# Two-layer trunk with expert mixtures: outputs of all experts but the last are gathered early, the last one's are spread by TensorE, and key groups wait for their own block

**Trace summary.** The page is one execution under the profiler, slowest core; times in us unless marked ns, Lnnn a source line. Parts: engine busy times, 40 slices in busy tenths (PEclk is TensorE's granted clock), DMA queues, the critical chain, the costliest instruction groups (busy, mean ns, idle before and its releaser), DMA issues.

```text
span 1741.9 us, 39107 instructions
## 1 busy us (share of the span) xinstructions
PE 1463.7 (84%) x15941; PEld 973.3 (56%) x15942; DVE 606.9 (35%) x1356; ACT 329.6 (19%) x669; POOL 35.0 (2%) x62
## 2 busy tenths in 40 slices
PE   6999999698987989772898979987888899966653
PEld 4888888455554655431787834456455556533331
DVE  5247522422222322214535346744222222211113
ACT  5441312100000000002331334522000000000000
POOL 2100000000000000001000000000000000000001
PEclk9999999799999999976889999999899999988886
DMA  5621225899999999997113122056699998999994
GB/s 195 219 99 49 97 97 226 321 395 423 425 422 423 421 421 417 427 422 285 58 53 109 50 84 85 25 193 266 264 412 423 422 405 322 407 422 423 421 420 158
DMA packets 101155, 488.02 MB, mean 280 GB/s; under 512 B 10656, under 2 KB 22800, under 8 KB 84464
## 3 DMA queue, kind: packets, MB, share of 16 engines
q1 hardware_dynamic: 76544, 457.19, 64.7%
q10 hardware_dynamic: 20528, 17.10, 3.1%
q0 software_dynamic: 4032, 13.01, 2.3%
HBM read 468.61 MB, written 18.64 MB: 280 GB/s over the span
## 4 chain that ended last, share of the span: by engine, by line
issue 46%; PE 26%; DMA 21%; ACTq 3%; DVE 3%; ACT 1%; POOL 1%; SPq 0%; POOLq 0%; DVEq 0%
DMA y_rows<-SCR 12%; DMA EB<-in_m_w 8%; PE ps L1075 7%; PE ps L1077 7%; PE ps L1076 7%; ACTq L582 3%; PE ps L1202 2%; DVE SCR L739 1%; PE ps L1272 1%; DMA EB<-y_rows,pos_i 1%; PE ps L1217 1%; DVE X L873 1%; PE ps L1346 1%; POOL EB L454 1%; PE ps L1184 1%
## 5 line engine op out<-in xcount | busy, mean ns | idle before, releaser
L1202 PE MATMUL ps<-EB,SCR 128*32 128x256 f32 x6016 | 382.8, 411 | 122.8 <-DMA EB<-in_m_w 94.9
L1202 PEld LDWEIGHTS ps<-EB,SCR 128*32 128x32 f32 x6016 | 218.9, 118 | 280.3 <-issue 193.1
L853 DVE TENSOR_TENSOR SCR<-SCR,ps 64x256 f32<-64x256 f32 x94 | 39.7, 423 | 611.3 <-ACT SCR L570 611.3
L1077 PE MATMUL ps<-EB_r 128*128 128x512 f32 x512 | 202.3, 395 | 0.0
L1184 PE MATMUL ps<-H,SCR 128*32 128x256 f32 x3072 | 187.7, 384 | 6.4 <-DVE SCR L784 6.4
L1217 PE MATMUL ps<-EB,SCR 128*32 128x256 f32 x3008 | 184.0, 385 | 2.3 <-issue 0.2
L575 ACT ACTIVATE SCR<-ps 128x256 f32 (+1 forms) x94 | 36.1, 384 | 593.9 <-issue 440.6
L1184 PEld LDWEIGHTS ps<-H,SCR 128*32 128x32 f32 x3072 | 108.4, 111 | 66.4 <-issue 9.3
L1217 PEld LDWEIGHTS ps<-EB,SCR 128*32 128x32 f32 x3008 | 105.4, 110 | 54.9 <-issue 20.2
L1075 PE MATMUL ps<-EB_r,H_r 128*128 128x512 f32 x320 | 129.3, 404 | 1.3 <-DVE EB L890 0.9
L1076 PE MATMUL ps<-EB_r,H_r 128*128 128x512 f32 x320 | 126.9, 396 | 0.0
(11 more groups left out here) (197 smaller groups left out, 1318.9 us busy)
## 6 DMA issues: line engine op xcount, KB each, us to landing
EB<-in_m_w SPq DMA_DIRECT2D x192, 2048.0 KB, 10.1
EB<-in_a_w_in SPq DMA_DIRECT2D x8, 2048.0 KB, 10.7
y_rows<-SCR ACTq DMA_DIRECT2D x376, 32.0 KB, 5.9
EB<-in_a_w_out SPq DMA_DIRECT2D x4, 2048.0 KB, 7.9
EB<-in_kv_w SPq DMA_DIRECT2D x4, 2048.0 KB, 15.3
EB<-in_b_w_qg SPq DMA_DIRECT2D x4, 2048.0 KB, 10.6
y_rows<-X SPq DMA_DIRECT2D x2, 2048.0 KB, 17.4
SCR<-ncum_rows ACTq DMA_DIRECT2D x16, 256.0 KB, 3.7
```

The source lines that it names most:

```text
L853: v.tensor_tensor(hid[0:HALF, :], silu[HALF:P, :], ps[0][HALF:P, 0:CW], ALU.mult).then_inc(m["hid"], 1)
L1077: return mm(o, left[1], right[0], start=False, stop=stop)
L1202: last = mm(ps[0][g * CAP:(g + 1) * CAP, 0:CW], xT[:, k, :], w[:, k, g % 2 * CW:(g % 2 + 1) * CW], start=k == 0, stop=k == KD - 1)
```

**Timings so far.**

| what | value |
|---|---|
| time, median of 3 runs | 1740.22 us (1738.03 to 1741.03) |
| profiled execution: its time, its span | 1743.63 us, 1741.9 us |
| busy: TensorE, VectorE, ScalarE | 84%, 35%, 19% |
| mean granted clock of TensorE | 0.933 |
| layer 0: first and last of the eight gathers begin on GpSimd | 809.25 and 818.40 us |
| layer 1: first and last of the eight gathers | 1719.32 and 1728.37 us |

**Computes.**

```python
def trunk(x):                                  # x: 512 tokens x 1024, float32
    x = x + sgu_mixer(rmsnorm(x))              # layer 0: gated mixer
    x = x + hierarchical_moe(rmsnorm(x), 0)
    k, v, cum = shared_kv(rmsnorm(x))          # keys (normalised by head), values, forget sums
    x = x + forgetting_attention(rmsnorm(x), k, v, cum)
    return x + hierarchical_moe(rmsnorm(x), 1)

def hierarchical_moe(h):                       # 4 groups of 8 experts
    # top-1 group, then the top-2 experts in it, with weights w
    for each token, each of its 2 experts e:
        hid = silu(h @ w1[e]) * (h @ w3[e])    # 1024 -> 512
        out[token] += w * (hid @ w2[e])        # 512 -> 1024
```

**Modification.** The last expert's items are taken out of the common loops. On VectorE a signal is raised as soon as all earlier items' rows are stored, and the gathers start on it; they go to parts of two other weight buffers, and their weights (`w_early`) are zero where a token's expert is the last one. Each late item gets a matrix Sw of routing weights (128 tokens x 32 slots for each of four blocks, repeated four times), which TensorE transposes; sixteen products of its transpose with the item's output spread it over the tokens into eight banks, and VectorE adds these to X. The next late item's steps wait for those additions where they share banks. Rows of `y_rows` from 512 on are filled with finite values at the start (before: from 1024 on), a third fill. In the key projection blocks 2 and 3 are transposed after groups 0 and 1, the third and fourth groups have banks of their own, and the turning of normed heads comes later. Semaphores of the router are shared by the layers.

```diff
-        y_got = EB[2][:, 0:2 * TILE].rearrange("p (i n) -> p i n", i=2 * NT)
+        y_got_at = [EB[0][:, TILE:2 * TILE].rearrange("p (i n) -> p i n", i=NT),
+                    EB[1][:, 2 * TILE:3 * TILE].rearrange("p (i n) -> p i n", i=NT)]
...
+        def head_bank(g):
+
+            return ps[4 + g % 4] if g - G_K in (2, 3) else ps[g % 2]
...
+        def spread_bank(half, g):
+            return ps[((0, 2, 3, 4), (1, 5, 6, 7))[half][g]]
...
-                pool.wait_ge(m["y_complete"], 1)
+                pool.wait_ge(m["y_early"], 1)
...
-                with act.Fori(1, total) as n:
+                with act.Fori(1, late) as n:
                     item_silu(n)
                     store_before(n)
                     item_output(n)
-                store_before(total)
+                store_before(late)
+                with act.Fori(0, n_late) as i:
+                    n = late + i
+                    item_silu(n)
+                    act.wait_ge(m["swT_tr"], i + 1)
+                    a.activation(SwT, ps[5][:, :], ACT.Copy).then_inc(m["swT"], 1)
+                    act.wait_ge(m["down"], n + 1)
+                    a.activation(y_late, ps[4][:, 0:CW], ACT.Copy).then_inc(m["y_out"], 1)
                 if before_end is not None:
                     before_end()
-                act.wait_ge(m["y_stored"], 16 * CG * total + 16 * CG + 1)
-                a.activation(junk[:, 0:1], eps[:, :], ACT.Copy).then_inc(m["y_complete"], 1)
...
+                dve.wait_ge(m["y_stored"], 16 * CG * late + 16 * CG + 1)
+                v.tensor_copy(col[:, 48:56], pos[:, :]).then_inc(m["y_early"], 1)
+                with dve.Fori(0, n_late) as i:
+                    n = late + i
+
+                    def late_link(ins, k):
+                        ins.then_inc(m["step"], 1)
+                        dve.wait_ge(m["step"], 2 * late + LATE_STEPS * i + k + 1)
+
+                    slots_of(n, late_link)
+                    late_link(v.tensor_tensor(eqs.rearrange("p k c j -> p (k c) j"),
+                                              eqs.rearrange("p k c j -> p (k c) j"),
+                                              w12[:, :].unsqueeze(2).to_broadcast([P, 8, CAP]), ALU.mult), 3)
+                    v.tensor_tensor(Sw, eqs[:, 0].unsqueeze(2).to_broadcast([P, NT, CG, CAP]),
+                                    eqs[:, 1].unsqueeze(2).to_broadcast([P, NT, CG, CAP]), ALU.add).then_inc(m["step"], 1)
+                    item_hid(n)
+                    item_rows(n + 1)
+                    item_hidT(n)
+                    item_xT(n + 1)
+                    select(n + 2, m, lambda ins, k: late_link(ins, k + SW_STEP))
+
+                    dve.wait_ge(m["added"], 2 * CG * i + 2 * CG)
+                    for half in range(2):
+                        dve.wait_ge(m["spread"], 2 * i + half + 1)
+                        for g in range(CG):
+                            x_g = X[:, 2 * half:2 * half + 2, g * CW:(g + 1) * CW]
+                            v.tensor_tensor(x_g, x_g, spread_bank(half, g)[:, :].rearrange("p (t n) -> p t n", t=2),
+                                            ALU.add).then_inc(m["added"], 1)
...
+                def late_turn(n, i, r0):
+                    pe.wait_ge(m["step"], 2 * r0 + LATE_STEPS * i + SW_STEP + 1)
+                    pe.wait_ge(m["added"], 2 * CG * i + 6)
+                    for c in range(NT):
+                        last = nc.tensor.transpose(ps[5][:, c * P:(c + 1) * P],
+                                                   Sw[:, c].rearrange("p g j -> p (g j)"), ident[:, :])
+                    last.then_inc(m["swT_tr"], 1)
+
+                def late_spread(n, i):
+                    pe.wait_ge(m["swT"], i + 1)
+                    pe.wait_ge(m["y_out"], n + 2)
+                    pe.wait_ge(m["xT"], n + 2)
+                    for half in range(2):
+                        if half == 1:
+                            pe.wait_ge(m["added"], 2 * CG * i + 2 * CG)
+                        for t in range(2):
+                            for g in range(CG):
+                                rows = slice(g * CAP, (g + 1) * CAP)
+                                last = mm(spread_bank(half, g)[:, t * CW:(t + 1) * CW],
+                                          SwT[rows, (2 * half + t) * P:(2 * half + t + 1) * P], y_late[rows, :],
+                                          start=True, stop=True)
+                        last.then_inc(m["spread"], 1)
...
+                        if is_late:
+                            pe.wait_ge(m["added"], 2 * CG * i + 1)
                         for k in range(KD):
                             for g in range(CG):
                                 w = (w1_sb, w3_sb)[g // 2][s]
                                 last = mm(ps[0][g * CAP:(g + 1) * CAP, 0:CW], xT[:, k, :],
                                           w[:, k, g % 2 * CW:(g % 2 + 1) * CW], start=k == 0, stop=k == KD - 1)
                         last.then_inc(m["up"], 1)
+                        if is_late:
+                            pe.wait_ge(m["added"], 2 * CG * i + 5)
                         gather(n + 1)
+                        if is_late:
+                            late_turn(n, i, r0)
...
-            for t in range(NT - 1):
+            for t in range(2):
                 transpose_dense_rows("kv", t)
...
-                        if n == "kv" and g == g0:
-                            transpose_dense_rows(n, NT - 1)
-                        if 4 * i + t >= 1:
-                            turn_heads(8 * r + 4 * i + t - 1)
+                        for q in turns[4 * i + t]:
+                            turn_heads(8 * r + q)
+                        if n == "kv" and i == 0 and t + 2 < NT:
+                            transpose_dense_rows(n, t + 2)
...
             def free_k(g):
-                if g - G_K >= 2:
-                    pe.wait_ge(kn_ready, g - G_K - 1)
+                if g - G_K >= 4:
+                    pe.wait_ge(kn_ready, g - G_K - 3 if g - G_K < 6 else g - G_K - 1)
...
-            project_heads("kv", T_K, G_K, 0, free_k)
+            project_heads("kv", T_K, G_K, 0, free_k, ((), (), (), (0, 1), (2, 3), (4,), (5,), (6,)))
```

More of the change, by code:

```diff
@@ L48 @@
 MAX_ITEMS = SLOTS // CAP + NE
-N_BASE = MAX_ITEMS + 2
+LATE_MAX = T // CAP
+N_BASE = MAX_ITEMS + LATE_MAX + 2
 Y_ROWS = MAX_ITEMS * CAP
@@ L54 @@
 BIG = 1e30
+SW_STEP = 4
+LATE_STEPS = SW_STEP + 2
 def trunk(nc, x_in, a_norm, a_w_in, a_b_in, a_v_norm, a_w_s, a_b_s, a_w_out, kv_norm, kv_w, kv_b_f, k_norm,
@@ L138, in trunk @@
         ysb = scr(7 * CW, 9 * CW)
+        y_late = scr(9 * CW, 10 * CW)
+        SwT = scr(10 * CW, 10 * CW + T)
+        Sw = scr(4 * D, 4 * D + T).rearrange("p (c g j) -> p c g j", c=NT, g=CG)
         at = [6 * COL]
@@ L160, in trunk @@
         pb = col[:, 32:40]
-        gw = col[:, 40:44]
+        w_early = col[:, 40:48]
         w12 = sb("w12", [P, 8])
@@ L231, in trunk @@
             moe.append({k: sem(f"moe{l}_{k}") for k in (
-                "router_loaded", "logits", "lists_in", "lists_out", "tables", "sel", "up", "silu", "hid", "gath", "xg", "hidT_tr", "hidT",
-                "xT_tr", "xT", "down", "y_out", "y_stored", "y_complete", "combined", "step")})
+                "sel", "up", "silu", "hid", "gath", "xg", "hidT_tr", "hidT",
+                "xT_tr", "xT", "down", "y_out", "y_stored", "combined", "step", "y_early", "swT_tr", "swT", "spread",
+                "added")})
             moe[l]["w13"] = sems(f"moe{l}_w13_", NBUF)
@@ L236, in trunk @@
             moe[l]["y_got"] = sems(f"moe{l}_y_got", NT)
+        logits_done = sem("logits_done")
+        lists_in = sem("lists_in")
+        lists_out = sem("lists_out")
+        tables = sem("tables")
+        router_loaded = sem("router_loaded")
         v_out = sem("v_out")
@@ L350, in moe_loads @@
                 load_expert(l, 2, (3,))
-                sp.wait_ge(m["tables"], 2)
+                sp.wait_ge(tables, 2 * l + 2)
                 with sp.Fori(1, NE // NBUF) as r:
@@ L363, in _ @@
                 load_tile(i)
-                r = SLOTS + (i - 2) * T
+                r = (i - 1) * T
                 if r < Y_ROWS:
@@ L376, in _ @@
             moe_loads(0)
-            ended = sp.value_load(n0_i[0:1, NE - 1:NE], min_val=1, max_val=MAX_ITEMS)
+            ended = sp.value_load(n0_i[0:1, NE - 1:NE], min_val=1, max_val=MAX_ITEMS - 1)
             sp.wait_ge(moe[0]["up"], ended)
@@ L454, in gather_outputs @@
                         g.indirect_dma_start(
-                            out=y_got[:, 2 * t + k, :], out_offset=None, in_=y_rows[:, :],
+                            out=y_got(t, k), out_offset=None, in_=y_rows[:, :],
                             in_offset=bass.IndirectOffsetOnAxis(ap=pos_i[:, 4 * k + t:4 * k + t + 1], axis=0),
@@ L483, in _ @@
             load_gain("kv", kv_norm)
-            pool.wait_ge(moe[0]["lists_in"], 1)
+            pool.wait_ge(lists_in, 1)
             load_router(1)
@@ L542, in router_rows @@
```

(98 more changed lines are left out.)

28 lines of the change are left out of this document (15 added, 13 removed).

**Forecast.** The prediction took a serial tail behind each mixture stage, not the expert weights, as the bound. About 10 us in the first stage and 2 us in the second sum to 12, taken as 11: 1729 us, 8 in 10 between 1722 and 1736.

**Effect.** Change in run time: -0.32%.

Over 20 runs of each, the changed kernel took 1737.25 us (median) against 1741.91 us for the kernel before, a ratio of 0.9968 with a 95% interval of 0.9958 to 0.9978: some 5.6 us (0.0032 times 1741.91), where 11 us were forecast and 1729 us predicted. The ratio is taken over the two whole sets of runs and is not exactly the quotient of the medians, which here is 0.9973. The profiled execution has a span of 1737.6 us and a mean granted clock of 0.938.

A forecast was written before the change was run, and what follows sets the result against it.

The forecast's parts named there:

- 10 us to the second row: End of the first mixture stage: row chain 4.5 to 5 us earlier plus key projection 5.5 us, about 10 us.
- The key projection can start 5.5 us sooner: After the first stage: keys need not wait for the third block; first group possible at about 831.2, 5.5 us more.
- layer 0's row chain comes 4.5 to 5 us sooner: First stage's end: gathers run during the last expert, combining starts near 812.4 unfed by gathers, 4.5 to 5 us earlier.
- Layer 1 gains 2 us: Second stage's end, two late blocks: combinations end near 1736.5, where they ended at 1738.8, about 2 us.
- the second late item was delayed as forecast: Second stage: second late block waits for the first's additions and its spread weights; output near 1720 instead of 1715.10.
- Sixteen spread products 1 to 2 us if row groups overlap, eight additions 5.1 us: Each late block: sixteen short products, 1 to 2 us with overlap, and eight 128x512 additions from PSUM, 5.1 us.
- The strongest contrary case: Late blocks: row groups do not overlap, 6.4 us for each of three blocks, about 1745 us; chance of slower 0.04.
- The sum took 1 us off for waits that the change might add: Whole kernel: terms sum to 12 us, 11 taken, since new waits are likelier than new gains.

**Why the forecast had the way right and twice the size.**

The measured outcome is a gain of 0.32%, and its main cause is the order of the key groups. With that order alone in the old kernel the ratio was 0.9963, and the keys started 6.4 us sooner after the last item's first products. The early gather alone measured 1.0003 (0.9987 to 1.0018). What kept the gain at half of the forecast is in part one wait: VectorE waits for the last early rows to land before it multiplies the last item's hidden values. With that wait moved behind them the whole kernel reached 0.9934 (0.9913 to 0.9955), and with the rows stored sooner 0.9941 (0.9921 to 0.9962), against 0.9968 (0.9958 to 0.9978) for the change as it is. That is some 11 us, the size that was forecast.

The wait is not all. The table cuts one profiled execution of each kernel at the same five points (us). An item's first products are those with w1 and w3; the first late item is the last expert's first.

| stretch | before | changed | changed, second execution | key order alone | early gather alone | changed, wait moved |
|---|---|---|---|---|---|---|
| start to the end of the last item's first products, layer 0 | 795.2 | 798.6 | 798.9 | 793.4 | 798.2 | 798.7 |
| to the first key group | 41.7 | 34.4 | 31.7 | 35.2 | 37.6 | 30.5 |
| to layer 1's first gathering product | 386.1 | 387.8 | 388.0 | 387.0 | 388.7 | 387.9 |
| to the end of the first late item's first products, layer 1 | 479.1 | 479.1 | 482.0 | 475.2 | 478.9 | 478.6 |
| to the end of the last combination | 36.8 | 34.7 | 34.4 | 37.0 | 34.2 | 34.1 |

The forecast gave 10 us to the second row (the keys start sooner) and 2 us to the last. In the changed kernel these two gained 9.3 us in one execution and 12.3 us in the other, and the other three rows lost 5.0 and 8.5 us. With the wait moved, the two rows gained 13.9 us and the others lost 4.7 us. So that kernel met the forecast's 11 us by a larger gain at the ends and a loss elsewhere. About 1.3 us of the loss is the second value load (below). The rest is not explained: the long stretches differ between executions of one kernel too (479.1 and 482.0 us), and between the kernel before and the key order alone, which are the same program there (479.1 and 475.2 us). One trace of most kernels cannot tell such a difference from a cost of the change.

- *The key projection can start 5.5 us sooner:* right. With the new order alone it was 6.4 us at the start of the keys; in that trace some 5.5 us were left at the start of layer 1's mixture.
- *The gathers run while the last expert is computed and cost it only the added transposes; layer 0's row chain comes 4.5 to 5 us sooner:* this step failed. It took the landing of the early rows as the gathers' concern alone. In the program the wait for it stands on VectorE, ahead of the last item's hidden values, and the trace shows VectorE's steps in the program's order: the signal at 800.49, the weights' matrix until 802.59, the hidden values at 802.62. ScalarE issued the last early store only at 794.34, since it first waited for the store before to land. That was 5.2 us after the output had been copied out of PSUM (788.81 plus 0.38). The rows had landed by 800.49, and the silu had been ready at 799.2. The weights' matrix, which needed nothing of those rows, was built behind the wait as well (1.9 us). The first normed row came 1.3 us sooner in one execution and 4.0 us sooner in another, relative to the item's first products. With the wait out of the way it was 5.2 us (21.9 against 27.1 us), a little more than the forecast said.
- *In one execution the item's second products took 3.52 us instead of 1.93 us:* not forecast. The granted clock was 0.55 in that stretch (near the 1.2 GHz level), after TensorE had been idle for 2.22 us ahead of the transposes of the weights' matrix; in the second execution of the same kernel it had been idle for 1.14 us there, and the clock stayed at 1.00, the 2.4 GHz level. This accounts for 1.6 of the 2.7 us by which the two output copies differ. That the wait brought the slow stretch about is not shown; it came in one of three traces with the wait in this place.

The windows of the changed kernel that show the clock (us and count of each engine, then granted clock, share of DMA, GB/s):

```profile
799.00:803.90 4.90, 2.68 (x36) 1.51 (x28) 3.07 (x8) 0.70 (x2) 2.35 (x3) 0.99 1.05 396
803.90:807.60 3.70, 3.60 (x33) 1.39 (x32) 1.39 (x5) 0.13 (x2) 2.79 (x4) 0.55 1.04 396
```

- *Layer 1 gains 2 us:* right. The last combination ends 34.7 and 34.4 us after the first late item's first products in two executions, and 36.8 us before, although the second late item was delayed as forecast.
- *Sixteen spread products 1 to 2 us if row groups overlap, eight additions 5.1 us:* right. They took 2.01 and 4.87 us.
- *The strongest contrary case, row groups one behind the other:* did not come about. For the sixteen products the trace counts 32 matrix instructions with a median of 375 ns, 12 us if they ran one by one, in 2.01 us. That products on distinct row groups run at the same time is what the Trainium skill, page "TensorE: Matmul & The Clock Gate", Part 3 (packing small matmuls), states; the trace agrees.
- *The sum took 1 us off for waits that the change might add, and had no term for the start of a mixture stage:* this failed as well. A second value load on VectorE delays that start by 0.63 us in layer 0 and 0.62 us in layer 1, about 1.3 us in all, and the stretches outside the two ends lost 5.0 and 8.5 us in the two traces of the changed kernel. Without the early gather and the key order, what the change adds at the starts measured 1.0007 (0.9988 to 1.0025), which leaves its cost open between nothing and 4 us.

What the wait costs adds up only roughly. The traces show 1.1 to 3.9 us for it at layer 0's output copy and 0.2 to 0.8 us at layer 1's (5.3 to 5.9 us after the first products against 5.1). The times show 0.0027 to 0.0034, some 5 to 6 us, with an uncertainty of about 4 us.

**What to carry to other kernels.**

When a change lets a transfer start early, look at which engine waits to give its signal, and what stands behind that wait in this engine's program; move the wait behind all work that does not need the data. The Trainium skill, page "DMA: Bandwidth & Descriptors", section "Rules for kernel authors", advises to issue a DMA early, compute, and wait on its semaphore late; here the wait behind the last item's work raised the signal later (801.73 instead of 800.49) and made the kernel faster (0.9934 instead of 0.9968), as that advice would have it. Test the parts of a change one by one: here the key order alone measured 0.9963 and the early gather alone 1.0003. And cut both traces at the same points over the whole span, as an end of a stage can gain what the stretches ahead of it lose.

**What the runs showed of the hardware that was not expected.**

- One more value load on VectorE ahead of a stage delayed TensorE by 0.63 us in layer 0 (idle 3.95 against 3.32 us).
- A store of four pieces of 32 KB took up to 6 and up to 10 us until all had landed, in a stretch with a DMA share of 1.0: one was issued from 794.34 and had landed by 800.49; the one before it was issued from 784.51, and the issue at 794.34 had waited for it.
